# Transpose mode for turns and bias sums, 144 pooling columns, and another order of the first loads, in a one-core decoder layer

**Profiler page.** The page is one execution under the profiler, slowest core; times in us unless marked ns, Lnnn a source line. Parts: engine busy times, 40 slices in busy tenths (PEclk is TensorE's granted clock), DMA queues, the critical chain, the costliest instruction groups (busy, mean ns, idle before and its releaser), DMA issues.

```text
span 1024.4 us, 10208 instructions
## 1 busy us (share of the span) xinstructions
PE 933.2 (91%) x4428; PEld 455.1 (44%) x4428; DVE 265.2 (26%) x379; ACT 135.6 (13%) x301; POOL 46.8 (5%) x85
## 2 busy tenths in 40 slices
PE   6999998999999999999969899988799779996984
PEld 4334434444446667777745334433343223432331
DVE  1005999763143331100142101110011100101001
ACT  4201111121024441000010110000000010100000
POOL 0002110100110000000000000000000000000000
PEclk9999999999999999999978999999999999999998
DMA  9955699954869998429458999999999999999991
GB/s 345 383 196 191 221 403 399 355 198 176 262 227 392 351 366 298 165 73 383 187 214 322 388 387 420 423 421 422 421 422 421 421 421 421 421 423 421 421 399 64
DMA packets 81041, 339.19 MB, mean 331 GB/s; under 512 B 7332, under 2 KB 11278, under 8 KB 56624
## 3 DMA queue, kind: packets, MB, share of 16 engines
q1 hardware_dynamic: 61263, 296.45, 72.8%
q10 hardware_dynamic: 15808, 33.84, 8.9%
q0 software_dynamic: 3920, 8.19, 2.3%
HBM read 329.71 MB, written 12.24 MB: 334 GB/s over the span
## 4 chain that ended last, share of the span: by engine, by line
PE 72%; DMA 23%; DVE 2%; ACT 1%; issue 1%; POOL 0%; ACTq 0%; SPq 0%; POOLq 0%; DVEq 0%
PE PS L874 70%; DMA ring<-in_w_up 10%; DMA ring<-in_w_gate 4%; DMA ring<-in_w_down 2%; DMA aux<-in_w_up 2%; DMA X<-in_cache_k 2%; DMA aux<-in_w_down 2%; DMA small<-in_small 1%; PE PS L955 1%; DMA X<-x_scr,pidx 1%; PE PS L1155 1%; DVE Z L1775 0%; PE PS L890 0%; DVE HT L1775 0%; PE PS L1045 0%
## 5 line engine op out<-in xcount | busy, mean ns | idle before, releaser
L874 PE MATMUL PS<-ring,HT 128*128 128x512 f32 (+2 forms) x1184 | 371.9, 603 | 9.8 <-DMA ring<-in_w_up 5.2
L874 PE MATMUL PS<-ring,Z 128*64 128x512 f32 (+2 forms) x912 | 243.3, 595 | 24.3 <-DMA ring<-in_w_up 6.6
L874 PEld LDWEIGHTS PS<-ring,HT 128*128 128x128 f32 (+2 forms) x1184 | 139.8, 156 | 206.4 <-issue 205.5
L874 PEld LDWEIGHTS PS<-ring,Z 128*64 128x64 f32 (+1 forms) x912 | 84.7, 142 | 148.9 <-issue 142.8
L874 PE MATMUL PS<-HT,ring 128*128 128x288 f32 x512 | 127.2, 407 | 0.6 <-issue 0.6
L874 PEld LDWEIGHTS PS<-HT,ring 128*128 128x128 f32 x512 | 96.0, 190 | 27.8 <-issue 2.5
L874 PE MATMUL PS<-aux,Z 128*64 128x512 f32 (+2 forms) x208 | 72.5, 525 | 4.3 <-DMA ring<-in_w_down 2.0
L874 PE MATMUL PS<-Z,X 128*128 128x256 f32 x128 | 41.9, 461 | 10.5 <-DMA X<-x_scr,pidx 4.8
L874 PEld LDWEIGHTS PS<-Z,X 128*128 128x128 f32 x128 | 33.0, 325 | 27.2 <-issue 13.0
L1835 DVE TENSOR_TENSOR Z<-Z,PS 128x512 f32<-128x512 f32 x8 | 5.5, 687 | 144.6 <-PE PS L874 144.6
L1775 DVE TENSOR_TENSOR Z<-PS,ln2R 128x512 f32<-128x512 f32 x16 | 11.1, 691 | 122.0 <-PE PS L874 122.0
(11 more groups left out here) (210 smaller groups left out, 527.9 us busy)
## 6 DMA issues: line engine op xcount, KB each, us to landing
ring<-in_w_gate SPq DMA_DIRECT2D x27, 2048.0 KB, 22.4
ring<-in_w_up SPq DMA_DIRECT2D x25, 2048.0 KB, 21.2
ring<-in_w_down SPq DMA_DIRECT2D x23, 2048.0 KB, 22.6
ring<-in_w_in ACTq DMA_DIRECT2D x12, 2048.0 KB, 16.7
ring<-in_w_o SPq DMA_DIRECT2D x8, 2048.0 KB, 12.9
ring<-in_cache_v SPq DMA_DIRECT2D x8, 1536.0 KB, 8.1
ring<-in_cache_v SPq DMA_DIRECT2D x32, 384.0 KB, 9.1
aux<-in_w_gate SPq DMA_DIRECT2D x5, 2048.0 KB, 24.8
```

Source lines behind the costliest of these rows:

```text
L874: return pe.matmul(out, lhsT, rhs, start=start, stop=stop, skip_group_check=True)
```

**Timings so far.**

| what | value |
|---|---|
| time, median of 3 runs | 1030.66 us (1028.71 to 1032.08) |
| time of the profiled execution | 1026.16 us |
| its span | 1024.4 us |
| PE busy (matmul) | 933.2 us, 91% of the span |
| VectorE, ScalarE busy | 265.2 us, 135.6 us |
| HBM read, mean DMA rate over the span | 329.71 MB, 331 GB/s |
| DMA rate in the slices 12 to 14 (307 to 384 us) | 392, 351, 366 GB/s |
| DMA rate in the slices 24 to 37 (615 to 973 us) | 399 to 423 GB/s, mostly 421 to 423 |
| chain that ended last | PE 72%, DMA 23%, VectorE 2% |

**Task.**

```python
def _mixer_inputs(x, ln1_w, w_in, q_norm_w, k_norm_w):
    z = _rms_norm(x, ln1_w) @ w_in
    q, k, v = ...                      # 16 heads x 64 each
    u = z[..., 3 * ATTN_WIDTH:]        # 4 groups x 256
    return _rms_norm(q, q_norm_w), _rms_norm(k, k_norm_w), v, u

def _dilated_prompt(q, k, v, bias_j, dilation, n_steps):
...
    scores = jnp.einsum('nbqhd,nbkhd->nbhqk', qb, kw) * SCALE + bias[None, None]
    p, lse = _softmax_stats(scores, valid[None, :, None])
    o = jnp.einsum('nbhqk,nbkhd->nbqhd', p, vw.astype(jnp.float32))

def _pool_mix(u, prefix, start, w_pool, pool_scale):   # windows 2, 4, 8, 16
...
        parts.append(win_sum / cnt - uf[..., sl])
    y = jnp.einsum('nlgc,gce->nlge', jnp.stack(parts, axis=2), w_pool)
    return y * pool_scale, comb[:, -POOL_BUF:]

# x = x + concat(attn, pool) @ w_o;  x = x + HierMoE(RMSNorm(x)), 16 experts of width 512, top 2 in one of 4 groups
```

**Change tried.** The diff does the following.

- The turns with `flip` (q of each head pair, the probabilities) and the sums of the sample scores with their bias (`all_scores`) are issued as PE transposes instead of matrix products; the result is the same.
- The first pooling product of a window has 144 output columns (REACH) instead of 256.
- The first prompt chunk is loaded in two halves of its columns, and the first half of the first weight tile in four pieces behind it. The first product waits for each piece on its own.
- The identity, 64 KB, and the two norm weights (columns 0 to 31 of `small`) are loaded alone at the start; the other constants are loaded when ScalarE has come to its ninth turned group. The squares of the rows come later on ScalarE.
- The sample rows are turned after the first product step and the second prompt chunk after the second; the bias table's product moves behind it. The fold table is made first on VectorE, and one store of the pooling state is issued later.

```diff
--- before.py
+++ after.py
@@ -36,6 +36,7 @@
 TILE = 512
 POOL_W = (2, 4, 8, 16)
 BUF = 15
+REACH = P + BUF + 1
 GW = PW // 4
 NB = 32
 EPS = 1e-6
@@ -263,6 +264,7 @@
 
     landed = [sem(f"landed{s}") for s in range(SLOTS + 3)]
     x_in = [sem(f"x_in{k}") for k in range(3)]
+    x0_late, norm_in = sem("x0_late"), sem("norm_in")
     eye_in, const_in, state_in, ln2_in = sem("eye_in"), sem("const_in"), sem("state_in"), sem("ln2_in")
     one_in, keys_in, T_in, pool_in = (sem(n) for n in ("one_in", "keys_in", "T_in", "pool_in"))
     g_stored, route_in = sem("g_stored"), sem("route_in")
@@ -346,7 +348,7 @@
         return sum(64 if m % 2 else 16 for m in range(n % 3, n + 1, 3))
 
     ORDER = (0, 2, 1)
-    TURN_BANKS = (6, 7, 2, 3)
+    TURN_BANKS = (6, 7, 4, 3)
     LAST_BANKS = (2, 7, 0, 1)
     FIRST_BANKS = (7, 2, 5, 1)
     block = ctx.enter_context(nc.Block())
@@ -380,12 +382,16 @@
 
     @block.sync
     def _(sp):
-        sp.dma_start(x_rows[:, 0, :], xp_t[:, 0, :]).then_inc(x_in[0], 16)
+        for half in range(2):
+            sp.dma_start(x_rows[:, 0, half * D // 2:(half + 1) * D // 2], xp_t[:, 0, half * D // 2:(half + 1) * D // 2]
+                         ).then_inc(x0_late if half else x_in[0], 16)
+        for r in range(4):
+            sp.dma_start(ring[:, 0, 2 * r * TILE:(2 * r + 2) * TILE].rearrange("p (c n) -> p c n", n=TILE),
+                         w_in_t[:, 2 * r:2 * r + 2, 0:TILE]).then_inc(landed[0] if r == 3 else piece_in[r], 16)
         sp.dma_start(x_rows[0:NS, 2, :], xs_t).then_inc(x_in[2], 16)
-        load_half(sp, w_in_t, 0, 0, 0)
+        load_half(sp, w_in_t, 0, 0, 1)
         sp.dma_start(x_rows[:, 1, :], xp_t[:, 1, :]).then_inc(x_in[1], 16)
         sp.dma_start(c_one, a["c_bias"]).then_inc(one_in, 16)
-        load_half(sp, w_in_t, 0, 0, 1)
         load_columns(sp, w_in_t, TILE, 1)
         sp.dma_start(c_keys, a["c_keys"][:, 0:KCOLS]).then_inc(keys_in, 16)
         sp.dma_start(relB[32:41], a["c_keys"][32:41, KCOLS:KCOLS + P]).then_inc(keys_in, 16)
@@ -538,10 +544,9 @@
 
     @block.gpsimd
     def _(pool):
-
-        pool.dma_start(o["pool_sample"][0, :, 0:BUF - DEC_T, :], a["state_pool"][0, :, DEC_T:BUF, :]).then_inc(pstored, 16)
         pool.wait_ge(normed, 1)
         pool.dma_start(q_scr, z[0:NS, 2, 0:AW]).then_inc(q_stored, 16)
+        pool.dma_start(o["pool_sample"][0, :, 0:BUF - DEC_T, :], a["state_pool"][0, :, DEC_T:BUF, :]).then_inc(pstored, 16)
         for r in range(4):
             for q in range(DC // RUN):
                 pool.dma_start(ln2R[32 * r:32 * r + 32, RUN * q:RUN * q + RUN].unsqueeze(2),
@@ -661,9 +666,8 @@
 
     @block.scalar
     def _(act):
-        act.dma_start(eye2[:, :], a["c_eye"]).then_inc(eye_in, 16)
-        act.dma_start(small[:, 0:508], a["small"][:, 0:508]).then_inc(const_in, 16)
-        act.dma_start(small[:, 508:524], a["small"][:, 572:588]).then_inc(const_in, 16)
+        act.dma_start(eye, a["c_eye"][:, 0:P]).then_inc(eye_in, 16)
+        act.dma_start(small[:, 0:32], a["small"][:, 0:32]).then_inc(norm_in, 16)
         act.wait_ge(root_in, 1)
         act.activation(stat[:, 114:115], stat[:, 3:4], ACT.Square).then_inc(tables_in, 1)
         def row_squares(k):
@@ -673,11 +677,16 @@
             act.activation(Z[0:m, k * D:(k + 1) * D], x_rows[0:m, k, 0:D], ACT.Square,
                            accum_out=stat[0:m, k:k + 1]).then_inc(squares, 1)
 
-        row_squares(0)
-        row_squares(2)
         for n in range(12):
             g, (t0, m) = n % 4, CHUNKS[ORDER[n // 4]]
+            if n == 4:
+                act.wait_ge(x0_late, 16)
+                row_squares(0)
+                row_squares(2)
             if n == 8:
+                act.dma_start(small[:, 508:524], a["small"][:, 572:588]).then_inc(const_in, 16)
+                act.dma_start(small[:, 32:508], a["small"][:, 32:508]).then_inc(const_in, 16)
+                act.dma_start(eye2[:, P:2 * P + 8], a["c_eye"][:, P:2 * P + 8]).then_inc(const_in, 16)
                 row_squares(1)
             act.wait_ge(h_moved, n + 1)
             act.activation(xT[:, 4 * g:4 * g + 4, t0:t0 + m],
@@ -759,7 +768,7 @@
             if g == 21:
                 head_roots(1)
                 act.wait_ge(eye_in, 16)
-                act.wait_ge(const_in, 32)
+                act.wait_ge(const_in, 48)
                 act.activation(stat[:, 112:113], eye[:, 0:1], ACT.Exp).then_inc(tables_in, 1)
             if g == 25:
                 act.wait_ge(sTk, 1)
@@ -883,6 +892,8 @@
             m = CHUNKS[k][1]
             if g == 0:
                 pe.wait_ge(x_in[k], 16)
+            if n == 2:
+                pe.wait_ge(x0_late, 16)
             if n >= 4:
                 pe.wait_ge(xT_kept, n - 3)
             for q in range(4):
@@ -891,7 +902,7 @@
                                    eye[0:m, 0:m])
             ins.then_inc(h_turned, 1)
 
-        for n in range(8):
+        for n in range(4):
             turn_x(n)
         pe.wait_ge(h_moved, 4)
 
@@ -904,13 +915,15 @@
                 t0, m = CHUNKS[k]
                 for c in range(8):
                     cc = half * 8 + c
+                    if n == 0 and k == 0 and half == 0 and c % 2 == 0:
+                        pe.wait_ge(landed[0] if c == 6 else piece_in[c // 2], 16)
                     ins = mm(PS[0:m, bank, :], hT[:, cc, t0:t0 + m], halves[half][:, c, :], cc == 0, cc == DC - 1)
                 return ins
 
             if r == 0:
                 if n:
                     pe.wait_ge(z_moved, 3 * n + 1)
-                pe.wait_ge(landed[2 * (n % 2)], 16 * (n // 2) + 16)
+                    pe.wait_ge(landed[2 * (n % 2)], 16 * (n // 2) + 16)
                 tokens(0, 0, 0)
             elif r == 1:
                 pe.wait_ge(landed[2 * (n % 2) + 1], 16 * (n // 2) + 16)
@@ -918,8 +931,8 @@
                 if n:
                     pe.wait_ge(part_moved, n)
                 else:
-                    pe.wait_ge(h_moved, 12)
-                    pe.wait_ge(xT_kept, 12)
+                    pe.wait_ge(h_moved, 8)
+                    pe.wait_ge(xT_kept, 8)
                 for cc in range(DC):
                     j = 32 * (cc % 4)
                     ins = mm(PS[j:j + NS, 2, :], hT[:, cc, SEQ:TOK], halves[cc // 8][:, cc % 8, :],
@@ -930,6 +943,8 @@
                     pe.wait_ge(z_moved, 3 * n + 3)
                 else:
                     pe.wait_ge(fold_ready, 1)
+                    pe.wait_ge(h_moved, 12)
+                    pe.wait_ge(xT_kept, 12)
                 tokens(1, 1, 0)
                 pe.wait_ge(part_moved, n + 1)
                 mm(PS[0:NS, 3, :], fold, part, True, True).then_inc(fold_done, 1)
@@ -1001,7 +1016,8 @@
                 s0, s1 = 4 * n, min(4 * n + 4, NKEY)
                 ins = mm(PS[:, 5 + n, 0:(s1 - s0) * P], relB, c_keys[:, s0 * P:s1 * P], True, n == 0)
                 for s in range(s0, s1) if n else ():
-                    ins = mm(PS[:, 5 + n, (s - s0) * P:(s - s0 + 1) * P], SF[:, s, :], eye, False, True)
+                    ins = pe.matmul(PS[:, 5 + n, (s - s0) * P:(s - s0 + 1) * P], SF[:, s, :], eye, start=False,
+                                    stop=True, is_transpose=True, skip_group_check=True)
                 ins.then_inc(scored, 1)
 
         def turn_probs():
@@ -1014,11 +1030,12 @@
 
         for g in range(32):
             column_part(g // 4, g % 4)
-            if g == 0:
-                for n in range(8, 12):
+            if g < 2:
+                for n in range(4 * g + 4, 4 * g + 8):
                     turn_x(n)
+            if g == 1:
                 pe.wait_ge(one_in, 16)
-                pe.wait_ge(const_in, 32)
+                pe.wait_ge(const_in, 48)
                 mm(PS[0:H, 5, 0:384], relP, c_one, True, True).then_inc(bias_mm, 1)
             if g == 10:
                 turn_queries()
@@ -1040,7 +1057,7 @@
             if i:
                 pe.wait_ge(qk_moved, 2 * i)
             for c in range(2):
-                mm(PS[:, 6, c * P:(c + 1) * P], z[:, c, i * P:(i + 1) * P], flip, True, True)
+                pe.transpose(PS[:, 6, c * P:(c + 1) * P], z[:, c, i * P:(i + 1) * P], flip)
             for c in range(2):
                 ins = pe.transpose(PS[:, 6, (2 + c) * P:(3 + c) * P], z[:, c, AW + i * P:AW + (i + 1) * P], eye)
             ins.then_inc(pT, 1)
@@ -1065,7 +1082,7 @@
                 pe.wait_ge(y_moved, i - 2)
             u0 = 3 * AW + g * GW + ch * P
             bank = PS[:, 7, :]
-            mm(bank[:, 0:256], z[:, 0, u0:u0 + P], c_pool[:, g * 256:(g + 1) * 256], True, False)
+            mm(bank[:, 0:REACH], z[:, 0, u0:u0 + P], c_pool[:, g * 256:g * 256 + REACH], True, False)
             mm(bank[:, 128:256], z[:, 1, u0:u0 + P], c_pool[:, 1024 + g * 128:1152 + g * 128], False, True)
             mm(bank[:, 256:288], state[:, g * GW + ch * P:g * GW + (ch + 1) * P],
                c_pool[0:DEC_B * BUF, 1536 + g * 32:1568 + g * 32], False, False)
@@ -1122,7 +1139,7 @@
                 pe.wait_ge(ppt_moved, i)
```

(12 more changed lines are left out.)

**Forecast.** PE, running its stages in order, was taken to bind up to the experts, then the weight stream at 421 to 423 GB/s. Start 4.5, pair-loop turns 6.9, work beside the softmax 1.1, bias sums 1.0: 13.5 us, hence 1017.2 us (1011 to 1023).

**After the run.** Faster: a run takes 1.2% less time than it did.

The changed kernel takes 1015.83 us (median of 4 runs, 1015.18 to 1017.62); the kernel before took 1029.68 us beside it. The medians lie 13.9 us apart. The ratio of the two kernels is put at 0.9881, with a 95% interval of 0.985 to 0.9912, so about 12 us are gone (9 to 15 us). The forecast was 1017.2 us.

What follows compares the result with a forecast made beforehand.

Steps and rivals of the forecast that it cites:

- Everything PE gains before the experts moves the end: Whole stretch up to the experts: whatever PE gains there should move the kernel's end by as much.
- The turns of the probabilities: Pair loop: six products (0.267 us each) become transposes (0.123 each), saving 0.86 us a pair, 6.9 us for eight.
- At most 0.33 us a pair from the work beside the softmax: Pair loop: q turns and pooling columns beside the softmax give at most 0.33 us a pair, 1.1 us in all.
- the forecast's 8.0 us for both: Pair loop: 6.9 us from turning the probabilities by transposes plus 1.1 us from the work beside the softmax.
- The 112 pooling columns: Pair loop, beside the softmax: cutting them was counted together with the q turns, 1.1 us in all for both.
- The bias sums: Sums of sample scores with their bias: seven issued as transposes save 0.144 us each, 1.0 us.
- The start: First loads and products: first product at 9.5 us instead of 15.27, second chunk exposes about 1 us, net gain 4.5 us.
- The late constants and the value cache: Bias product and pair loop: constants land at about 44 us, cache keeps 10.3 us a pair; about 1038 us, held unlikely.

**Why the prediction was right.**

The main cause of the gain is the loop over the eight head pairs, which went from 10.27 to 9.27 us a pair. The six turns of the probabilities, which PE can start only when the softmax has ended, and behind which the rest of PE's work waits, became transposes and gave 0.72 us of it; the q turns, beside the softmax, gave nearly all of the other 0.28 us. The second cause is the new order of the first loads. Measured apart, the transposes alone (loop and bias sums) took the kernel to 0.9932 of its time (about 7.0 us, 3.3 to 10.6) and the new start alone to 0.9954 (about 4.7 us, 2.9 to 6.5); together that is 11.7 us, and the whole change has 0.9881, 12.2 us. The two parts add up within these intervals. That the loop is the larger of the two rests on the traces (7.8 us in the loop and 0.9 us in the bias sums), since the intervals of the times overlap.

- **Everything PE gains before the experts moves the end.** This held within what one trace can show. The w_o stage began 10.2 us earlier (390.38 to 380.20 us) and the profiled span shrank by 8.7 us. The 1.5 us between are mostly 64 products in the expert stage, 13.91 us before and 15.60 us after. With the transposes alone they took 15.61 us, with the start alone 15.56 us, but with the whole change and one block of the sample's values left out of its output 13.91 us again, so the change does not force the longer time; the kernel before was profiled once.
- **The turns of the probabilities, forecast at 0.86 us a pair.** From the first of the six to the next weight load they took 1.33 us as products and 0.61 us as transposes, 0.72 us less. With these alone made products again the period was 10.01 us, 0.74 us above 9.27 us. The forecast divided the busy time of a group of six products (1.60 us) by six and that of a group of eleven transposes (1.35 us) by eleven. Each busy time holds the modelled end of its last instruction, which weighs more in a group of six: six transposes in a row have 0.87 us, 0.146 us each and not 0.123 us. Compared in groups of the same size, or by the distance to the next instruction, the saving is 0.12 us a turn and not 0.144 us.
- **At most 0.33 us a pair from the work beside the softmax, counted as 1.1 us in all.** The bound held: it was 0.28 us a pair in the steady pairs, since the turn of the probabilities had started 0.33 us behind the end of the softmax and now starts 0.05 us behind it. But eight times that is 2.2 us, so the 1.1 us were too little, by as much as the step before was too large: 0.72 + 0.28 = 1.00 us. That the forecast's 8.0 us for both stand against 7.8 us in the trace (302.58 to 390.38 us became 300.18 to 380.20 us) is luck in the sum.
- **The 112 pooling columns, counted with the q turns.** They add nothing once the turns are transposes: with all 256 columns the period was 9.28 us, with 144 columns 9.27 us. The q turns alone take 0.27 us out of PE's work beside the softmax, which leaves nearly nothing of the 0.33 us. In the changed kernel the softmax of 5.44 us sets the pace: with four more products a pair left out beside it, the period stayed at 9.27 us and PE only waited longer. What the columns would give in the kernel before, without the q turns, no run measured.
- **The bias sums, forecast at 1.0 us.** The stretch of PE in which they lie, up to the turns of the sample's probabilities, took 39.02 us before and 38.13 us after, 0.89 us less for the seven sums (0.13 us each).
- **The start, forecast at 4.5 us.** The time is right (4.7 us, 2.9 to 6.5), but only about half of it comes the way the forecast put it. The first product came at 9.93 us, estimated 9.5, which is 5.3 us earlier than before. At the fold product of the first tile 2.2 us were left (43.99 to 41.83 us). The first product took 9.17 us to the next instruction instead of 8.43 us; the turn of the sample rows (1.1 us) moved behind it; and from the turn of the second chunk to the product that uses it 3.95 us passed instead of 2.59 us (26.29 - 23.70), of which the forecast had counted about 1 us. The mis-sized terms are the first two: it had 5.8 us at the first product and 1 us off for the second chunk, which left 0.3 us for them down to its 4.5 us. It also had the second half of the first weight tile landing at 17 us; it landed at 19.1 us (14.2 us behind its issue at 4.86 us). In two of the kernels with the new start (the probabilities as products, and one block left out of the sample's output) the first product took only 7.1 us, and PE then waited 1.25 and 1.04 us for that half, so a faster first product helps only down to there. The fold product stood at 40.69, 41.71, 41.83 and 42.83 us in the four kernels with the new start, and at 43.99 and 44.70 us in the two with the old one (the kernel before, and the one with the transposes alone).

  The other half came at a place that the forecast did not name: PE's wait for the second block of near keys ended at 156.50 and 157.48 us in the two kernels with the old start, and at 150.57, 153.14, 153.21 and 153.30 us in the four with the new one, 4.4 us earlier on average. Of these, 2.6 us come from the earlier issue of that load and 1.9 us from its shorter time. It took 18.9 and 19.2 us with the old start, where it was issued 1.2 to 1.6 us behind a load of 1.5 MB of far keys, and 16.3 to 17.9 us with the new one, where it was issued 0.6 to 1.1 us ahead of it. That the order of these two is the reason is only argued from the traces; no run swapped them alone.
- **The late constants and the value cache, the strongest way to a slower end.** The forecast feared that the constants would take 24.4 us to land and that the loads of the value cache would hold the loop at 10.3 us a pair. Neither happened. The constants were issued at 20.6 to 21.9 us and landed 5.2 to 6.7 us later, ahead of the bias product at 32.74 us, and PE had no wait for them. The value cache kept up with the shorter pairs: the longest wait for it was 0.2 us with the whole change and 0.5 us with the transposes alone. The stretch from 320 to 395 us ran at 378 GB/s after and 339 GB/s before.

Six turns of 128x128 in float32 took 0.61 us as transposes instead of 1.33 us as products, to the next weight load, a factor of 2.2. The Trainium skill gives the transpose mode of trn2, on its page "TensorE: Matmul & The Clock Gate", section "Terms", as four times faster for FP32. This case's trace shows less.

**What to carry to other kernels.**

A permutation by a matrix product in float32 is cheaper as a transpose, by 0.12 us for 128x128 here, but the saving counts in full only where PE is the last to arrive: look at the distance between the end of the softmax and the turn that waits for it, not at PE's busy share. Work that stands behind such a chain is worth its whole length, work beside it only what PE is behind the chain (0.33 us a pair here, of which 0.28 us were had). Two busy times are compared in groups of the same size. Where a first load is made smaller, ask also what its users were ordered against and when the next load lands: turns that move behind a product came back here as 1.1 us of turns and 1.4 us more around the second chunk.

**What was not expected of the hardware.**

The granted clock of TensorE fell to its lower level (1.2 of 2.4 GHz) for some microseconds in some executions and not in others, behind similar waits. Eighty products behind the wait for the second block of near keys took 18.06 us in the kernel before, although PE had waited 3.7 us ahead of them, and 19.95 us with the transposes alone, after a wait of 3.9 us. They took 19.64 us in the changed kernel after a wait of 2.6 us (granted clock 0.54 and 0.61 in the stretches 154 to 156 and 156 to 158 us) and 19.57 us with the start alone after 2.7 us. They took 18.06 us again after waits of 1.0 us (the changed kernel with the probabilities as products) and 1.5 us (with one block of the sample's values left out of its output). At the entry to the loop over the head pairs, behind two waits of 0.8 us, the granted clock from 300 to 320 us averaged 0.83 with the new start alone (0.50 from 306 to 310 us) and 1.00 in the kernel before. Two stretches of the changed kernel's trace ran slower than before, these eighty products (1.58 us) and 64 products of the expert stage (1.69 us), 3.3 us together; without them its span would lie 12.0 us below that of before instead of 8.7 us, close to the 12.2 us of the times.

Why the clock falls in one execution and not in another stays open here. The Trainium skill says on its page "TensorE: Matmul & The Clock Gate", Part 1, that the chip watches PE's activity in a rhythm of its own, which does not start anew with the kernel, and that the point at which the clock rises therefore varies from run to run. These traces show that for the fall too similar waits have either outcome; no run tests the reason.
